# Block 0's front rebuilt: pooling means as band products on TensorE, modulation strips spread over four stages

## The chip, the core and the metric

The kernel runs on one core of a Trainium2 chip. The metric is the device time of one execution in microseconds. Three runs of the kernel before took 2392.62, 2393.76 and 2395.36 us; the median is 2393.76 us.

## The reference, cut to what matters

The model has two blocks. Each has a mixer and a mixture of experts, and both take tokens that are normalised and modulated by rows computed from `c` and `c_ctx`. Block 0's mixer is a pooling mixer over 1024 latent and 256 context tokens of width 1024, all in fp32.

```python
mod_l = (silu_c @ mod_w[i] + mod_b[i])          # 6 parts of 1024: shift1, scale1, gate1, shift2, scale2, gate2
h = rms_norm(x) * (1 + scale1) + shift1
cs = jnp.pad(jnp.cumsum(h, axis=1), ((0, 0), (1, 0), (0, 0)))
lo, hi = jnp.clip(t - w // 2, 0, n), jnp.clip(t + w - w // 2, 0, n)     # w = 2, 4, 8, 16 by column group
pooled = (cs[:, hi] - cs[:, lo]) / (hi - lo) - h
y = jnp.einsum('bngc,gcd->bngd', pooled, w_pool).reshape(b, n, d) * scale
x = x + gate1 * y
aff = softmax(modulate(x, shift2, scale2) @ w_router)                   # 16 experts, each takes its top tokens
```

The window mean and the subtraction are linear in the tokens. A token's 1/rms is one number for each token, and the scale and shift are one number for each column.

## The kernel before, in words

Tokens stand in tiles of 128 (8 latent, 2 context), one token a partition; turned ("transposed") they stand with the column on the partition. The program is a row of stages, each a block in which the five engines run their own instruction lists and meet at its end. `mod_w` (24 MiB a block) is read in strips of 512 columns, two chunks of 1 MiB each, through a ring of four places, `raw`; a chunk may be issued when the chunk four before it has been used (`chunk_done`, a count). For each chunk TensorE makes products with two-column weights (L292). ScalarE copies the finished strip out of PSUM (L304), and TensorE turns it into columns (L279).

- Setup (`setup`), then `modulation_stage`: all twelve strips of block 0. The tokens are loaded by GpSimd's queue, a tile after every second chunk, and VectorE sums their squares when the last has landed (L413, L416).
- `norm_stage` "norm0a": scales each tile, turns it on TensorE, and ScalarE and VectorE write the modulated columns `ht`.
- `pool_gains` and `broadcast_rows` "rows0b": the row pool_scale * gate1 is spread over the partitions.
- `pool_stage`: VectorE makes the window sums by doubling, corrects the ends of each stream and subtracts (L1456 to L1478). GpSimd multiplies the weights by the gain row (L1505). TensorE multiplies in fp32 (L1496), VectorE adds to `x` (L1444). Four strips of block 1 run beside, in TensorE's order ahead of the mixer's products.
- "rows0c": six rows are spread.
- `norm_stage` "norm0b": sum of squares, root, modulated `h`, stored by SP to `h_lat` (L540) with a copy of `x` (L542). TensorE turns `h` (L668) and multiplies by the router with `w_router` as weights, 16 columns, and 128 token columns moving (L656). At the end the 16 x 1280 result is copied and turned into `logits` (L594, L679). SP issues four chunks of block 1's strips before the first store (L534).
- `choice_stage`: VectorE finds each expert's tokens in 16 rounds, and eight strips of block 1 run beside on TensorE: the products of strip j, then the turning of strip j - 1.
- The experts, then block 1, whose `norm_stage` "norm1b" has the same router code, for eight tiles.

Within a stage each engine keeps the order in which the code issues. fp32 products are two instructions each in the trace; products of fp32r operands are one.

Of the kernel before, what the change touches and what calls it, by code (L numbers as in the profile page):

```python
# [30 lines left out]
MOD_BESIDE_POOL = 4  # L31
# [6 lines left out]

PAD = 8
OFF_LAT = PAD  # L40
OFF_CTX = OFF_LAT + N_LAT + 2 * PAD
PADDED = OFF_CTX + N_CTX + PAD

# [13 lines left out]
class Core:  # L57


    def __init__(self, nc, io, stack):  # L60
# [33 lines left out]
        self.x_landed, self.lru_stored = lasting("x_landed"), lasting("lru_stored")  # L94
# [51 lines left out]
def pairs(engine, streams):  # L146


    yield 0, 0
    with engine.Fori(1, T_LAT // 2) as e:  # L150
        yield e, 0
    if streams == 2:
        yield T_LAT // 2, 1
# [20 lines left out]
def setup(core):  # L174

    nc, io = core.nc, core.io
    with ExitStack() as st:
# [5 lines left out]
        with core.block() as block:  # L183
            @block.sync
            def _(sp):
                sp.dma_start(rows[:], io["vecs"]).then_inc(rows_landed, 16)
                sp.dma_start(brows[:], io["mod_b"]).then_inc(rows_landed, 16)

# [16 lines left out]
            def _(dve):  # L205

# [14 lines left out]
class Modulation:  # L221
# [6 lines left out]
    BODY = 2  # L228

    def __init__(self, core, block, start=0, strips=6 * D // BANK):  # L230

        self.core, self.block, self.start, self.STRIPS = core, block, start, strips
        self.first = core.chunks
        core.chunks += 2 * strips

    def allocate(self, stack):

        core, block, start = self.core, self.block, self.start
        nc = core.nc
        self.row_banks = [stack.enter_context(nc.psum_tensor(f"mod{block}_{start}_rows{i}", [P, BANK], F32)) for i in range(2)]  # L240
        self.col_bank = stack.enter_context(nc.psum_tensor(f"mod{block}_{start}_cols", [P, BANK], F32))
        self.rows = [stack.enter_context(nc.sbuf_tensor(f"mod{block}_{start}_row{i}", [P, BANK], F32)) for i in range(2)]
        self.cleared = core.sem(f"mod_cleared{block}_{start}")
        self.copied = core.sem(f"mod_copied{block}_{start}")
        self.turned = core.sem(f"mod_turned{block}_{start}")
        self.ready = core.sem(f"mod_ready{block}_{start}")
        return self

    def strips(self, engine):

        for i in range(self.BODY):
            yield 0, i
        with engine.Fori(1, self.STRIPS // self.BODY) as e:
            for i in range(self.BODY):
                yield e, i

    def load(self, sp, early=None):

        w = self.core.io["mod_w"][self.block].rearrange("(h k p) (u m) -> p h k u m", p=P, h=2, m=BANK)
        for e, i in self.strips(self.core.nc.sync):  # L260
            if early is not None and early != isinstance(e, int):
                continue
            for h in range(2):
                load_chunk(self.core, sp, self.first + 2 * i + h, w[:, h, :, ds(e * self.BODY + (self.start + i), 1), :],
                           lambda place: place[:].rearrange("p (k u m) -> p k u m", k=KC // 2, u=1), e, 2 * self.BODY)

    def clear(self, dve):

        for bank in self.row_banks:
            self.core.nc.vector.memset(bank[:], 0.0).then_inc(self.cleared, 1)  # L270

    def products(self, pe):
        core, nc = self.core, self.core.nc

        def turn(i, count):

            pe.wait_ge(self.copied, count + 1)
            for c in range(BANK // P):
                last = nc.tensor.matmul(self.col_bank[:, ds(count * 8 + 2 * c, 2)], self.rows[i][:, c * P:(c + 1) * P],  # L279
                                        core.pick[:], start=True, stop=True)  # L280
            last.then_inc(self.turned, 1)

        pe.wait_ge(self.cleared, 2)
# [1739 lines left out]
```

## Time and profile before

| | us |
|---|---|
| median of three runs | 2393.76 |
| the profiled execution | 2394.39 |
| its span, first to last instruction | 2392.8 |
| setup and `modulation_stage` | 0 to 94 |
| norm0a, pool gains, rows0b | 94 to 126.7 |
| `pool_stage` | 126.7 to 208.2 |
| rows0c | 208.2 to 222.9 |
| norm0b | 222.9 to 273.2 |
| `choice_stage`, block 0 | 273.2 to 322.6 |
| norm1b | 1713.5 to 1744.9 |

The profile is of one execution, 0.63 us above the median. In its rows PE is TensorE's matmul pipe, PEld its weight loads, DVE VectorE, ACT ScalarE, POOL GpSimd and SP the engine that issues most DMAs. PEclk is the granted share of TensorE's 2.4 GHz, 0.50 being the level of 1.2 GHz. In the first 94 us the column reads 1.00 although a chunk's products take 1.89 us there, as they do later at 0.50, so it says nothing of that stretch.

### The profile page before, as it was taken

How to read it: one execution, taken by the hardware profiler on the slowest of the kernel's cores; microseconds unless marked ns; L12 is line 12 of the kernel's file. 1: busy time of each engine (PE TensorE's matmuls, PEld its weight loads, DVE VectorE, ACT ScalarE, POOL GpSimd, SP SyncE). 2: the span in 40 equal slices, each digit the busy share in tenths (PEclk: the TensorE clock that was granted, in tenths of full speed). 3: DMA queues.
4: the chain of work that ended last, by engine and by line, in shares of the span. 5: the costliest groups of instructions: out<-in, count | busy, mean ns of one | idle time of the engine just before them, and what ended most of it. 6: DMA issues, size and time to landing. Idle time of an engine off the chain costs nothing. (4 is left out here: it accounts for less than half of the span.)

```text
span 2392.8 us, 31583 instructions
## 1 busy us (share of the span) xinstructions
PE 2056.1 (86%) x11240; PEld 1684.2 (70%) x11240; DVE 1758.7 (73%) x2092; ACT 1249.9 (52%) x1278; POOL 312.0 (13%) x139
## 2 busy tenths in 40 slices
PE   6666779999999999999838899929819999999993
PEld 2334459988899998888726777718517888888882
DVE  1585868887788888877554786762578999999993
ACT  1302345555555555555365667640317777777772
POOL 0010002222223222222100111100000110111010
PEclk9978769999999999999958999969859999999996
DMA  9442697888778888878350212030249999999994
GB/s 349 162 159 92 265 322 255 270 259 263 256 243 267 269 272 266 265 252 266 95 158 14 62 31 97 36 123 27 97 174 378 388 394 404 391 391 400 398 356 158
DMA packets 253183, 557.85 MB, mean 233 GB/s; under 512 B 12271, under 2 KB 165063, under 8 KB 228551
## 3 DMA queue, kind: packets, MB, share of 16 engines
q1 hardware_dynamic: 239783, 509.92, 58.9%
q0 software_dynamic: 13344, 47.19, 7.2%
q8 instruction: 34, 0.56, 0.1%
q14 instruction: 22, 0.18, 0.0%
HBM read 510.93 MB, written 46.14 MB: 233 GB/s over the span
## 5 line engine op out<-in xcount | busy, mean ns | idle before, releaser
L945 PE MATMUL moe_gu<-moe_x,moe_w_hi 128*128 128x320 f32 x2048 | 527.2, 343 | 0.9 <-DVE moe_x L1043 0.9
L1036 DVE TENSOR_TENSOR moe_w_lo<-raw,moe_w_hi 128x2048 fp32r<-128x2048 f32 x192 | 437.7, 2287 | 67.0 <-ACT moe_w_hi L990 67.0
L945 PE MATMUL moe_gu<-moe_x,moe_w_lo 128*128 128x160 f32 x2048 | 452.5, 241 | 0.0
L945 PEld LDWEIGHTS moe_gu<-moe_x,moe_w_lo 128*128 128x128 f32 x2048 | 380.2, 191 | 0.6
L945 PEld LDWEIGHTS moe_gu<-moe_x,moe_w_hi 128*128 128x128 f32 x2048 | 368.6, 189 | 2.5 <-DVE moe_x L1043 1.1
L990 ACT ACTIVATE moe_w_hi<-raw 128x2048 fp32r<-128x2048 f32 x192 | 364.7, 1909 | 3.8 <-PEq L107 3.8
L1332 DVE TENSOR_TENSOR moe_w_lo<-raw,moe_w_hi 128x2048 fp32r<-128x2048 f32 x128 | 289.5, 2286 | 18.5 <-ACT moe_w_hi L1292 18.2
L1292 ACT ACTIVATE moe_w_hi<-raw 128x2048 fp32r<-128x2048 f32 x128 | 245.3, 1918 | 94.4 <-PEq L107 40.0
L963 PE MATMUL moe_y_sum<-moe_w_hi,moe_h 128*128 128x512 f32 x512 | 201.5, 394 | 0.0
L907 POOL DMA_INDIRECT x_lat<-moe_y,index_t x16 | 89.2, 5574 | 665.1 <-DVE moe_y_ctx L1077 665.1
L1332 DVE TENSOR_TENSOR moe_w_lo<-row_raw,moe_w_hi 128x2048 fp32r<-128x2048 f32 x64 | 146.4, 2289 | 27.3 <-ACT moe_w_hi L1292 27.3
L1017 ACT ACTIVATE moe_part<-moe_gu 128x320 f32<-128x320 f32 x128 | 56.2, 439 | 192.8 <-PE moe_gu L945 192.8
L1292 ACT ACTIVATE moe_w_hi<-row_raw 128x2048 fp32r<-128x2048 f32 x64 | 122.6, 1917 | 29.4 <-PE moe_y_sum L1258 17.2
L963 PEld LDWEIGHTS moe_y_sum<-moe_w_hi,moe_h 128*128 128x128 f32 x512 | 96.2, 188 | 39.0
L292 PE MATMUL mod_rows<-raw,silu_c 128*2 128x512 f32 x384 | 84.8, 985 | 44.1 <-DMA raw<-in_mod_w 43.9
L1258 PE MATMUL moe_y_sum<-moe_w_hi,moe_h_hi 128*128 128x512 f32 x256 | 102.3, 400 | 2.9 <-issue 2.9
L1258 PE MATMUL moe_gate_sum<-moe_w_hi,moe_x_hi 128*128 128x512 f32 x256 | 102.0, 398 | 2.4 <-DVE moe_x_lo L1339 2.4
L970 PE MATMUL moe_y_ctx_sum<-moe_w_lo,moe_h 128*32 128x512 f32 x256 | 101.0, 395 | 0.0
L1258 PE MATMUL moe_y_sum<-moe_w_hi,moe_h_lo 128*128 128x512 f32 x256 | 100.8, 394 | 0.0
L1258 PE MATMUL moe_y_sum<-moe_w_lo,moe_h_hi 128*128 128x512 f32 x256 | 100.8, 394 | 0.0
L970 PE MATMUL moe_y_ctx_sum<-moe_w_hi,moe_h 128*64 128x512 f32 x256 | 100.3, 392 | 0.0
L1258 PE MATMUL moe_gate_sum<-moe_w_lo,moe_x_hi 128*128 128x512 f32 x256 | 100.2, 392 | 0.0
(277 smaller groups left out, 4124.2 us busy)
## 6 DMA issues: line engine op xcount, KB each, us to landing
raw<-in_moe_w_up SPq DMA_DIRECT2D x126, 1024.0 KB, 6.8
raw<-in_moe_w_gate SPq DMA_DIRECT2D x98, 1024.0 KB, 7.0
raw<-in_moe_w_down SPq DMA_DIRECT2D x96, 1024.0 KB, 6.6
raw<-in_mod_w SPq DMA_DIRECT2D x48, 1024.0 KB, 10.4
row_raw<-in_moe_w_down SPq DMA_DIRECT2D x32, 1024.0 KB, 7.2
row_raw<-in_moe_w_gate SPq DMA_DIRECT2D x30, 1024.0 KB, 7.7
raw<-in_lru_w_in SPq DMA_DIRECT2D x8, 1024.0 KB, 9.2
x<-in_x POOLq DMA_DIRECT2D x8, 512.0 KB, 6.6
```

The costliest lines, as they stand in the source:

```text
L292: last = nc.tensor.matmul(self.row_banks[i][rows, :], core.silu_c[:, GROUPS * h + q, :], core.raw[at % RING][:, BANK * q:BANK * (q + 1)], ...
L907: nc.gpsimd.indirect_dma_start(to, bass.IndirectOffsetOnAxis(ap=index, axis=0), add[:], None, compute_op=ALU.add).then_inc(added_s, 16)
L945: last = nc.tensor.matmul(out[:, 0:cols * slots], w[at][:, col:col + P], x[:, k, 0:cols, :], start=k == 0 and n == 0, stop=k == KC - 1 and ...
L963: last = nc.tensor.matmul(y_sum[c][:], a, b, start=k == 0 and n == 0, stop=k == KC - 1 and n == 2)
L970: last = nc.tensor.matmul(y_ctx_sum[0:rows * SLOTS_CTX, BANK * c:BANK * (c + 1)], a, b, start=k == 0 and n == 0, stop=k == KC - 1 and n == 1)
L990: nc.scalar.activation(w_hi[s % PLACES][:], core.raw[(first + s) % RING][:], ACT.Copy).then_inc(hi_done, 1)
L1017: nc.scalar.activation(part[j % 2][:], gu_view(j, 1), ACT.Copy).then_inc(part_done, 1)
L1036: nc.vector.tensor_tensor(w_lo[s % PLACES][:], core.raw[(first + s) % RING][:], w_hi[s % PLACES][:].bitcast(F32), ALU.subtract).then_inc(c ...
L1258: last = nc.tensor.matmul(sums[:, n, :], a[:, k, :], w[:, cols], start=k == 0 and m == 0, stop=k == KC - 1 and m == 2)
L1292: nc.scalar.activation(w_hi[place][:], ring.raw[(static(e, t) + LEAD) % ring.PLACES][:], ACT.Copy)\
L1332: nc.vector.tensor_tensor(w_lo[place][:], ring.raw[(static(e, t) + LEAD) % ring.PLACES][:], w_hi[place][:].bitcast(F32), ALU.subtract).the ...
```

## The change

The front of block 0 is written anew.

- `setup` issues the loads of all tokens, and of a table `band` (128 x 1716, host-made constants: for each window and each kind of tile, first, middle or last, the averaging weights with the identity subtracted), ahead of every strip.
- `window_stage` replaces `modulation_stage`, norm0a and VectorE's sums. ScalarE sums squares as tiles land, VectorE scales ten copies of the band by 1/rms, and TensorE multiplies each 128 x 128 piece of `x` as weights with the band of its tile, in fp32: ten tiles in 12 pieces of 7 to 143 columns for each of the eight column blocks k, onto zeros written by three fp32r products. The sums come out turned. ScalarE and VectorE split them, times the scale column, into `p_hi` and `p_lo`; the shift only matters at the ends of the streams and is added there. Six strips (scale1, shift1, gate1) stand between.
- `pool_stage` makes the mixer's product in fp32r, three passes (hi hi, hi lo, lo hi), by tile; the gain row multiplies the result on VectorE; ScalarE sums squares for the next norm. Six strips beside.
- norm0b gets `rstd` ready made. Four strips of block 1 stand beside its tiles 1, 3, 5 and 7; ScalarE issues the chunk loads that follow each. The router is multiplied the other way round, in norm1b too: the turned tokens are the 128 x 128 weights and the 16 router columns move, straight into `logits`.
- `choice_stage` has the remaining eight strips of block 1, each turned before the next one's products. A strip now has one PSUM bank in place of two.
- `pairs` is unrolled in all norm stages.

```diff
 def setup(core, x, band):
+                sp.dma_start(band[:], io["band"]).then_inc(core.band_landed, 16)
+                for n in range((T_LAT + T_CTX) // 2):
+                    src, at = (io["x"][0], 2 * n) if 2 * n < T_LAT else (io["ctx"][0], 2 * n - T_LAT)
+                    sp.dma_start(x[:, 2 * n:2 * n + 2, :], src.rearrange("(t p) d -> p t d", p=P)[:, at:at + 2, :])\
+                      .then_inc(core.x_in_landed[n], 16)
...
-class Modulation:
+class Strips:
+    def product(self, pe, j):
+        core, nc = self.core, self.core.nc
+        if j == 0:
+            pe.wait_ge(self.cleared, 1)
+        wait(pe, self.copied, j)
+        for h in range(2):
+            at = self.first + 2 * j + h
+            landed(core, pe, at)
+            for q in range(GROUPS):
+                rows = slice(GROUP_ROWS * q, GROUP_ROWS * q + 2)
+                last = nc.tensor.matmul(self.row_bank[rows, :], core.silu_c[:, GROUPS * h + q, :],
+                                        core.raw[at % RING][:, BANK * q:BANK * (q + 1)], start=h == 0, stop=h == 1)
+            last.then_inc(core.chunk_done, 1)
+    def turn(self, pe, j, finished=0):
+        pe.wait_ge(self.copied, j + 1)
+        for c in range(BANK // P):
+            last = self.core.nc.tensor.matmul(self.col_bank[:, at:at + 2], self.row[:, c * P:(c + 1) * P], self.core.pick[:],
...
 def norm_stage(...)      # scalar
+                    if e * 2 + i in strip_of:
+                        j = strip_of[e * 2 + i]
+                        beside.copy_out(act, j)
+                        if j + 2 < len(beside.numbers):
+                            beside.load(act, j + 2)
+                        else:
+                            ahead.load(act, j + 2 - len(beside.numbers))
...                       # tensor
-                        last = nc.tensor.matmul(by_expert_sum[0:EXPERTS, ds((e * 2 + i) * P, P)], w_router[:, k, :],
-                                                ht[i][:, k, :], start=k == 0, stop=k == KC - 1)
+                        last = nc.tensor.matmul(logits[:, (e * 2 + i) * EXPERTS:(e * 2 + i + 1) * EXPERTS], ht[i][:, k, :],
+                                                w_router[:, k, :], start=k == 0, stop=k == KC - 1)
...
+                    if t - 1 in strip_of:
+                        beside.turn(pe, strip_of[t - 1])
+                    if t in strip_of:
+                        beside.product(pe, strip_of[t])
...
 def choice_stage(...)
-                    beside.products(pe)
+                    for j in range(len(beside.numbers)):
+                        beside.product(pe, j)
+                        beside.turn(pe, j)
...
+def window_stage(core, x, rstd, band, w_pool, p_hi, p_lo, mod, ahead, first):
+                def window_sums(k):
+                    wait(pe, lo_done, 2 * (k - 1))
+                    wait(pe, ends_made, 4 * (k - 1))
+                    for b, n in enumerate((BANK, BANK, N_CTX)):
+                        nc.tensor.matmul(sums[k % 2][:, BANK * b:BANK * b + n], zeros[:],
+                                         zeros[:].unsqueeze(1).to_broadcast([P, n // P, P]), start=True, stop=False)
+                    for i, (t, _, at, col, n) in enumerate(pieces):
+                        if k == 0:
+                            pe.wait_ge(band_scaled, t + 1)
+                        last = nc.tensor.matmul(sums[k % 2][:, at:at + n], x[:, t, k * P:(k + 1) * P],
+                                                scaled[t][:, k // 2, col:col + n], start=False,
...
+                window_sums(0)
+                window_sums(1)
+                chunk_done(core, pe, first)
+                strip(0)
+                strip(1)
+                window_sums(2)
+                strip(2)
+                window_sums(3)
+                window_sums(4)
+                strip(3)
+                window_sums(5)
+                window_sums(6)
+                strip(4)
+                window_sums(7)
+                strip(5)
...                       # scalar: copy_out 0 and 1, turned_hi 0 and 1, copy_out 2, turned_hi 2 and 3, ...
+                def turned_hi(k):
+                    act.wait_ge(summed, k + 1)
+                    for s, cols in enumerate((lat, ctx)):
+                        nc.scalar.activation(p_hi[:, k, cols], sums[k % 2][:, cols], ACT.Identity, scale=scale(k, s))\
+                          .then_inc(hi_done, 1)
...
 def pool_stage(...)
+                for t in range(tiles):
+                    wait(pe, scaled, t - 1)
+                    for g in range(len(WINDOWS)):
+                        for kk in range(2):
+                            for m, (a, w) in enumerate(((hi, w_hi), (hi, w_lo), (lo, w_hi))):
+                                last = nc.tensor.matmul(y[t % 2][:, g // 2, cols], a, w[:, of], start=kk == 0 and m == 0,
+                                                        stop=kk == 1 and m == 2)
+                    last.then_inc(product, 1)
+                    if t < 2:
+                        spread_row(t)
+                    if t - 1 in strip_of:
+                        mod.turn(pe, strip_of[t - 1])
+                    if t in strip_of:
+                        mod.product(pe, strip_of[t])
```

In TensorE's list the first stage after setup began, before, with the products of a strip (`mod_0_rows` is the strip's PSUM bank, `raw` the ring):

```order
L292 MATMUL mod_0_rows<-raw,silu_c 2x512 [waits raw_landed0,mod_cleared0_0]
L292 MATMUL mod_0_rows<-raw,silu_c 2x512 x3
L292 MATMUL mod_0_rows<-raw,silu_c 2x512 [waits raw_landed1]
L292 MATMUL mod_0_rows<-raw,silu_c 2x512 x3
L292 MATMUL mod_0_rows<-raw,silu_c 2x512 [waits raw_landed2]
```

Now, in the middle of that stage, the band products of one column block (`win_sums`) follow a turned strip, after a wait for VectorE's part of the block two before:

```order
L285 MATMUL mod_1_cols<-pick,mod_1_row 128x2 [waits mod0_1_copied]
L285 MATMUL mod_1_cols<-pick,mod_1_row 128x2 x3
L1399 MATMUL win_sums<-win_zeros 128x512 [waits win_ends_made,win_lo_done]
L1399 MATMUL win_sums<-win_zeros 128x512
L1399 MATMUL win_sums<-win_zeros 128x256
L1404 MATMUL win_sums<-win_scaled,x 128x136
L1404 MATMUL win_sums<-win_scaled,x 128x143 x2
L1404 MATMUL win_sums<-win_scaled,x 128x135
L1404 MATMUL win_sums<-win_scaled,x 128x8
```

The strip's products no longer open the stage; the tokens do, and strips stand between column blocks. In norm0b TensorE's list now reads, for tiles 1 to 3 (`norm0b_turned` the turned tile, `logits` the router's product):

```order
L611 MATMUL norm0b_turned<-ident,norm0b_h 128x128 x7
L599 MATMUL logits<-w_router,norm0b_ht 128x16 [waits norm0b_out_hi,norm0b_out_lo]
L599 MATMUL logits<-w_router,norm0b_ht 128x16 x7
L269 MATMUL mod_1_rows<-raw,silu_c 2x512 [waits raw_landed1,mod1_1_cleared]
L269 MATMUL mod_1_rows<-raw,silu_c 2x512 x3
L269 MATMUL mod_1_rows<-raw,silu_c 2x512 [waits raw_landed2]
L269 MATMUL mod_1_rows<-raw,silu_c 2x512 x3
L611 MATMUL norm0b_turned<-ident,norm0b_h 128x128 [waits norm0b_out_hi,norm0b_out_lo,norm0b_h_ready]
L611 MATMUL norm0b_turned<-ident,norm0b_h 128x128 x7
L599 MATMUL logits<-w_router,norm0b_ht 128x16 [waits norm0b_out_hi,norm0b_out_lo]
L599 MATMUL logits<-w_router,norm0b_ht 128x16 x7
L285 MATMUL mod_1_cols<-pick,mod_1_row 128x2 [waits mod1_1_copied]
```

A strip's eight products and its turning have come between the tiles, and the router's products have 16 moving columns.

## Rows read from the trace of the kernel before

**Rows 1.** Windows by stage: busy us of each engine, PEclk, DMA share, GB/s.
```profile
5.00:94.00 89.00, 65.86 (x288) 23.91 (x288) 18.99 (x58) 10.18 (x16) 5.55 (x10) 1.00 0.92 342
94.00:126.70 32.70, 19.56 (x88) 13.46 (x88) 22.61 (x58) 17.09 (x42) 0.00 (x0) 0.84 0.00 1
126.70:208.20 81.50, 57.57 (x256) 37.88 (x256) 71.03 (x90) 2.39 (x4) 10.11 (x2) 0.81 0.33 117
208.20:222.90 14.70, 12.06 (x24) 5.11 (x24) 7.26 (x6) 6.14 (x6) 0.00 (x0) 0.88 0.00 0
222.90:273.20 50.30, 34.22 (x250) 27.01 (x250) 32.22 (x41) 20.63 (x41) 0.00 (x0) 0.83 0.77 294
273.20:322.60 49.40, 37.66 (x200) 13.98 (x200) 38.63 (x103) 6.40 (x10) 0.00 (x0) 0.65 0.88 311
1713.50:1744.90 31.40, 26.86 (x200) 21.30 (x200) 23.84 (x30) 13.78 (x27) 0.00 (x0) 0.88 0.67 268
```

**Rows 2.** Waits, 0 to 340 us: engine, line, released by: total us, times, longest.
```profile
DVE first_squares L416 <- DMA x<-in_ctx: 68.1, 1, 68.1
DVE norm0b_h L621 <- DMA h_lat<-norm0b_h: 8.6, 1, 8.6
DVE choice_lists L757 <- PE choice_out L790: 7.1, 1, 7.1
```

**Rows 3.** Timeline 4.9 to 13 us, first chunks: start, us, instructions, idle before.
```profile
5.08 7.72 SPq L138 DMA_DIRECT2D raw<-in_mod_w  x5
10.31 1.89 PE L292 MATMUL mod_rows<-raw,silu_c 128*2 128x512 f32 x8 [6.31 <-DMA raw<-in_mod_w]
12.94 1.03 PE L292 MATMUL mod_rows<-raw,silu_c 128*2 128x512 f32 x4 [0.74 <-DMA raw<-in_mod_w]
```

**Rows 4.** Lines by form, 0 to 340 us: busy us, mean ns, idle before.
```profile
L624 DVE TENSOR_TENSOR norm0b_h<-norm0b_h,rows 128x1024 f32<-128x1024 f32 x10 | 12.2, 1224 | 0.3
...
L555 ACT ACTIVATE norm0b_squares<-x 128x1024 f32 x6 | 6.3, 1048 | 0.0
...
L619 DVE TENSOR_SCALAR norm0a_h<-x,rstd 128x1024 f32 x6 | 4.5, 742 | 0.0
```

**Rows 5.** Timeline of TensorE, pool products of fp32, 256 columns.
```profile
196.36 10.60 PE L1496 MATMUL pool_out<-pool_scaled,ht 128*128 128x256 f32 x48 [1.74 <-DVE x L1444]
```

**Rows 6.** Timeline of TensorE, strips in the choice stage, 289 to 303 us.
```profile
291.06 1.87 PE L279 MATMUL mod_cols<-pick,mod_row 128*128 128x2 f32 x8
292.86 3.69 PE L292 MATMUL mod_rows<-raw,silu_c 128*2 128x512 f32 x16
...
298.28 3.47 PE L292 MATMUL mod_rows<-raw,silu_c 128*2 128x512 f32 x16
301.68 1.05 PE L279 MATMUL mod_cols<-pick,mod_row 128*128 128x2 f32 x8
```

**Rows 7.** Windows of TensorE: us, busy, PEclk, DMA share, GB/s.
```profile
290.00:294.00 4.00, 4.00 (x24) 0.50 1.05 388
212.50:222.00 9.50, 9.16 (x22) 0.99 0.00 0
```

**Rows 8.** Timeline of TensorE, fp32r products of 256 columns, first and last of 24.
```profile
1280.08 0.28 PE L1626 MATMUL lru_x_sum<-t_hi,lru_w_hi 128*128 128x256 f32 x1
...
1282.83 0.28 PE L1626 MATMUL lru_x_sum<-t_hi,lru_w_lo 128*128 128x256 f32 x1
```

**Rows 9.** Timeline of TensorE, norm1b, 1716 to 1745 us.
```profile
1716.91 1.97 PE L668 MATMUL norm1b_turned<-ident,norm1b_h 128*128 128x128 f32 x8 [0.62 <-DVE norm1b_h L624]
1718.81 3.14 PE L656 MATMUL norm1b_by_expert_sum<-norm1b_ht,w_router 128*16 128x128 f32 x16
1721.88 1.09 PE L668 MATMUL norm1b_turned<-ident,norm1b_h 128*128 128x128 f32 x8
1722.90 1.92 PE L656 MATMUL norm1b_by_expert_sum<-norm1b_ht,w_router 128*16 128x128 f32 x16
...
1744.12 0.67 PE L679 MATMUL logits<-ident,norm1b_by_expert 16*128 16x16 f32 x8 [1.10 <-ACT norm1b_by_expert L594]
```

More of the change, by code:

```diff
@@ L146, in pairs @@
 def pairs(engine, streams):
-    yield 0, 0
-    with engine.Fori(1, T_LAT // 2) as e:
+    for e in range(T_LAT // 2):
         yield e, 0
@@ L233, in __init__ @@
         self.first = core.chunks
-        core.chunks += 2 * strips
+        core.chunks += 2 * len(self.numbers)
     def allocate(self, stack):
[L238 to L242, printed above, removed]
@@ L322, with wait_ready @@
+    def wait_ready(self, eng, n):
+        eng.wait_ge(self.ready, sum(1 + (p in (1, 4)) for p in self.parts[:n]))
 class Decay:
@@ L647, in _ @@
                 copy_hi(*LAST)
+                if beside:
+                    for n in range(len(beside.parts)):
+                        beside.finish(dve, n)
             @blk.tensor
@@ L769, in _ @@
                 if beside:
-                    beside.finish(dve)
+                    for n in range(len(beside.parts)):
+                        beside.finish(dve, n)
             @blk.scalar
@@ L795, in _ @@
                 if beside:
-                    beside.load(sp, early=False)
+                    for j in range(2, len(beside.numbers)):
+                        beside.load(sp, j)
                 if ring:
@@ L1402, in pool_stage @@
+def pool_stage(core, x, rstd, w_pool, p_hi, p_lo, mod, ahead):
+    nc = core.nc
+    tiles = T_LAT + T_CTX
+    w_hi, w_lo = w_pool
+    strip_of = {t: t - 2 for t in range(2, 2 + len(mod.numbers))}
     with ExitStack() as st:
@@ L1420, in _ @@
             def _(sp):
[L1421 to L1424 removed]
+                for j in range(2, len(mod.numbers)):
+                    mod.load(sp, j)
+                for j in range(2):
+                    ahead.load(sp, j)
@@ new lines, in _ @@
+                for t in range(tiles):
+                    dve.wait_ge(product, t + 1)
+                    dve.wait_ge(row_made, stream(t) + 1)
+                    wait(dve, added, t - 1)
+                    nc.vector.tensor_tensor(change[t % 2][:], y[t % 2][:].rearrange("p n m -> p (n m)"), gain_row[:, stream(t), :],
+                                            ALU.mult).then_inc(scaled, 1)
+                    dve.wait_ge(scaled, t + 1)
+                    nc.vector.tensor_tensor(x[:, t, :], x[:, t, :], change[t % 2][:], ALU.add).then_inc(added, 1)
@@ L1512, in load_lru_chunk @@
+                for n in range(len(mod.parts)):
+                    mod.finish(dve, n)
+                dve.wait_ge(root, 1)
+                nc.vector.reciprocal(rstd, rstd).then_inc(rstd_ready, 1)
 def load_lru_chunk(core, sp, first, e, i):
```

537 lines of the change are left out of this document (274 added, 263 removed).

## The prediction

> **What bounds the kernel now.** I read the front by stage first. The windows [rows 1] show which engine is full in each stretch: from 5 to 94 us the DMA share is 0.92 at 342 GB/s and nothing else is, so 29 MiB of strips and tokens set that stage; from 94 to 126.7 no byte moves, and TensorE, VectorE and ScalarE take turns; from 126.7 to 208.2 VectorE is busy 71.0 of 81.5 us with window sums; in norm0b TensorE has 34.2 and VectorE 32.2 of 50.3; in the choice stage VectorE has 38.6 and TensorE 37.7 of 49.4. The waits [rows 2] say what ends late: VectorE stands 68.1 us for the last tokens while strips load, 8.6 us in norm0b for a store, and 7.1 us at the end of the choice for TensorE's last strips. So the front's 322.6 us are a chain of stages with different bounds. The change takes apart the first three, and makes TensorE do more in almost all. The question becomes TensorE's price for each piece and the clock it has.
>
> **Prices of TensorE's pieces.** An fp32 instruction of 256 columns takes 10.60 / 48 = 0.221 us in a dense run [rows 5]; an fp32r product of 256 columns starts every (1282.83 - 1280.08) / 23 = 0.120 us [rows 8]. A turning (eight instructions with 128 x 128 weights and two columns) takes 1.80 us start to start at the low level and 1.05 us at the high one, 0.225 and 0.13 for each instruction: a floor for anything with full weights. A strip's products take 3.63 us (292.86 to 296.49) at the low level [rows 6], so about 1.85 at the high. Turning a tile takes 1.90 or 1.02 us, the router's old product 3.07 or 1.9 us [rows 9].
>
> **Window stage.** The tokens come first: from about 2 us (estimate) the queue has the band, 0.84 MiB, and 5 MiB of tokens at 12.94 - 10.31 = 2.63 us a MiB, behind 5.23 - 2.63 = 2.6 us of latency [rows 3]: landed at 20.0. Two squares of 1.05 us with their read-out are left, 2.6. Root, reciprocal and a function table have no close row; I take 1.9 (0.5 to 3). The first band is scaled in 0.742 x 572 / 1024 = 0.41 us [rows 4]. TensorE starts at 25.0. A column block is 12 fp32 pieces, 24 instructions: ten pieces near 140 columns cost 0.12 us an instruction by [rows 5], below the floor of 0.13, so 3.1 us; the zeros, 1280 columns of fp32r, 0.6; together 3.7 at the high level and 6.9 at the low. This shape stands in no row; its ends are 3.0 and 6.9. TensorE has been idle, so I price the first two at 6.9 and 5.3 and the other six at 3.7: 34.4 us. A strip is products, ScalarE's copy of 0.6 with hops of 0.15, and a turning, in series: 3.65 or 6.2 us, and I take the middle, 4.9, six times: 29.6. The third block waits for the scale column, ScalarE's pass and VectorE's pass of the first, 4.7. Behind the last strip stand one more pass of each and the ends, 5.5. Sum 25.0 + 34.4 + 29.6 + 4.7 + 5.5 = 99 us, bounds 88 (all high) and 131 (all low). The 14 MiB of pool weights and strips beside need 37 us of DMA and hide; four places in the ring let the loads run two strips ahead.
>
> **Pool stage.** 240 fp32r products at 0.120 are 28.8 us; spreading two gain rows 8 x 0.44 = 3.5; six strips without the copy, which ScalarE makes under other products, 2.9 each, 17.4; head and last tile (two passes of 1.22, a square, a root) 4.9. All high 54.6, all low about 99. TensorE is dense here, so near the first: 58. VectorE's 2 x 1.22 a tile lies under TensorE's 2.9. The two stages end at 157 where the old ones ended at 208.2: **-51**. The six rows of rows0c stay, 14.7.
>
> **norm0b.** ScalarE no longer sums squares, and no chunk is queued on SP ahead of the first store, so the 8.6 us wait goes. But what is late next is TensorE. The router's product now has 128 x 128 weights, 16 instructions at 0.225 or 0.13: 3.6 or 2.1 us. Two tiles with a strip are 2 turned tiles, 2 router products, a strip's products and its turning; between products and the next router product TensorE waits, as ScalarE stands behind the chunk, copies it and issues two loads before it copies the tile: 3.8 + 7.2 + 3.6 + 1.8 + 0.4 = 16.8 us at the low level, 2.0 + 4.2 + 1.85 + 1.05 + 1.2 = 10.3 at the high. VectorE's pace is 6.4 for two. Four pairs at the middle, 13.6, make 54.4; before them 11.4 (two tiles and a router product, low), behind them 4.4: 70 us against 50.3, **+20**, bounds 55 and 84. DMA has 18 MiB here, 47 us, so it is covered at either end.
>
> **Choice stage.** Eight strips as before, but each turned before the next products, so ScalarE's copy is no longer covered: 6.2 us at the low level, where DMA brings one every 5.4 (298.28 - 292.86). VectorE already waits 7.1 for the last, so each microsecond counts. A third at the high level gives 5.7 instead of 5.3: **+3.5** (0 to +8).
>
> **norm1b.** Same router code, no strips. At the high level a tile is 1.0 + 2.1, under VectorE's 3.3, and the copy and turning at the end (L594, L679) go: -2. At the low level TensorE sets the pace: from 1718.8, eight router products of 3.6 and six tiles of 1.90, plus 0.6, end at 1759.6 instead of 1744.8: +14.8. Which? Before, the level rose in the router's first product at 1721, which moved 128 columns without a pause. The new product moves 16. The nearest row is the turning: between 290 and 294 TensorE is busy 4.00 of 4.00 us with turning and strip products and the clock is 0.50 [rows 7]; in rows0c, with dense products of 512 columns, it is 0.99. So I take the low level here, **+14.8**, and a half-way mix in norm0b. The Trainium skill, "TensorE: Matmul & The Clock Gate", section "What's actually happening", says that a monitor sets the clock by how busy TensorE has recently been, and the default is the lower level. Read as plain busy time, a norm1b in which TensorE never pauses would run at the high level; this trace's row at 290 us speaks against that reading. By that rule the time would be the first rival's.
>
> **Sum.** -51.2 + 20 + 3.5 + 14.8 = -12.9. The profiled execution, 2392.8 of span and 1.6 around it, goes from 2394.4 to 2381.5; the median of runs, 2393.8, to 2381.
>
> **Rivals.**
> 1. The router's products keep the clock. For it: TensorE would hardly pause. Against: the row at 290. norm0b then takes 55 and norm1b ends 2 us early: 2381 - 15 - 17 = 2349.
> 2. norm0b runs low throughout, 84 us: 2395, no change. For it: strips and router products both moved few columns; against: the turned tile behind a strip's products makes a dense stretch.
> 3. Slower: strips between the column blocks and tiles keep TensorE at the low level in the first two stages too. Window stage 18 us and pool stage 18 us longer than I priced: 2417. It decides from a joint 13 us. For it: the strips' rows at 0.50; against: full products of 143 and 256 columns stand around them, and the pool products before held 0.81 although they paused for VectorE.
> 4. That the tokens don't come first or the strips starve for DMA: the ring and the queue rule it out within a few microseconds, no share of its own.
>
> **Chances.** The forecast 0.48, from 2372 to 2390; rival 1 0.22, rival 2 0.15, rival 3 0.15. What a measurement of this kernel can tell from no change is about 0.2%, 4.8 us. Faster: nearly all of the forecast's share and rival 1's, 0.69; within 0.2%: rival 2 and a rim, 0.16; slower 0.15. The likeliest one's own range is 2368 to 2392; to hold the time 8 in 10 it must reach rival 1 and into rival 3: 2345 to 2408.
>
> **What would show it.** In the profile after: TensorE's first `win_sums` product near 25 us, pool stage starting near 99 and ending near 157; the fourth or fifth column block's 24 instructions in about 3.1 us; norm0b near 70 us with TensorE nearly always busy and no wait on `h_lat`; norm1b with 1.97 us a turned tile and PEclk near 0.5. I am wrong if norm1b keeps its length, if the window stage ends beyond 115, or if VectorE or a DMA is what norm0b waits for.

## The result, and the profile after

| | us |
|---|---|
| before, median of 4 runs | 2393.35 (2392.62 to 2395.36) |
| changed, median of 4 runs | 2358.53 (2357.91 to 2359.21) |
| changed / before | 0.9853, 95% interval 0.9836 to 0.9870 |
| forecast | 2381, range 2345 to 2408 |
| profiled execution, span | 2357.6, before 2392.8: -35.2 |

The kernel became faster by nearly three times the forecast gain, 34.8 us instead of 12.9. The time lies in the range and the direction was right, but the size was wrong. The windows by stage of the changed kernel (length; busy us and instructions of PE, PEld, DVE, ACT and POOL; granted clock, DMA share, GB/s) answer to [rows 1]: window stage, pool stage, rows0c, norm0b, choice stage, norm1b.

```profile
24.50:88.70 64.20, 49.47 (x357) 38.48 (x358) 26.87 (x79) 15.87 (x23) 0.00 (x0) 0.91 0.70 244
88.70:145.20 56.50, 51.84 (x392) 40.34 (x392) 28.05 (x32) 16.77 (x29) 0.00 (x0) 0.95 0.63 224
145.20:161.90 16.70, 13.54 (x24) 5.55 (x24) 7.62 (x8) 6.14 (x6) 0.00 (x0) 0.80 0.00 0
161.90:231.90 70.00, 63.92 (x336) 49.93 (x336) 31.22 (x34) 7.96 (x15) 0.00 (x0) 0.60 0.75 272
231.90:283.30 51.40, 39.63 (x200) 15.99 (x200) 36.52 (x92) 6.37 (x10) 0.00 (x0) 0.60 0.88 305
1669.20:1713.60 44.40, 40.65 (x193) 40.18 (x193) 25.21 (x35) 14.36 (x28) 0.00 (x0) 0.50 0.51 201
```

The table has two halves. In the first two rows TensorE runs high (0.91, 0.95), busy 49.5 of 64.2 us in the window stage and 51.8 of 56.5 in the pool stage. In norm0b and norm1b it is as full as in the pool stage (63.9 of 70.0, 40.7 of 44.4), but at 0.60 and 0.50, and there the change costs time.

The ledger, cut at the places of the table ahead of the change (the parts are rounded):

| | before | changed | difference | forecast | miss |
|---|---|---|---|---|---|
| to the end of the pool stage | 208.2 | 145.1 | -63.1 | -51.2 | -11.9 |
| rows0c | 14.7 | 16.1 | +1.4 | 0 | +1.4 |
| norm0b | 50.3 | 70.7 | +20.4 | +20 | +0.4 |
| choice stage, block 0 | 49.4 | 53.4 | +4.0 | +3.5 | +0.5 |
| to the experts' first product | 13.5 | 12.7 | -0.8 | 0 | -0.8 |
| norm1b, first turning to the choice's first | 33.5 | 44.4 | +10.9 | +14.8 | -3.9 |
| recurrent stage | 291.7 | 287.5 | -4.2 | 0 | -4.2 |
| norm1a | 82.6 | 81.4 | -1.2 | 0 | -1.2 |
| all other stages | 1648.9 | 1646.3 | -2.6 | 0 | -2.6 |
| span | 2392.8 | 2357.6 | -35.2 | -12.9 | -22.3 |

So the pool stage, norm0b and the choice came out close, and three things did not: the window stage (-10.3 of the first row), norm1b (-3.9), and 8 us in stages where I had priced nothing. The timeline of TensorE in the window stage of the changed kernel shows the first (start, duration, line, instructions, in brackets the idle time ahead and what ended it):

```profile
24.55 5.50 PE L1404 MATMUL win_sums<-win_scaled,x 128*128 128x136 f32 x24 [15.62 <-DVE win_scaled L1494]
...
30.48 2.97 PE L1404 MATMUL win_sums<-win_scaled,x 128*128 128x136 f32 x24
33.38 1.90 PE L269 MATMUL mod_rows<-raw,silu_c 128*2 128x512 f32 x16
35.99 1.05 PE L285 MATMUL mod_cols<-pick,mod_row 128*128 128x2 f32 x8 [0.72 <-ACT mod_row L276]
36.98 1.90 PE L269 MATMUL mod_rows<-raw,silu_c 128*2 128x512 f32 x16
...
45.05 1.41 PE L1399 MATMUL win_sums<-win_zeros 128*128 128x512 f32 x3 [4.41 <-DVE win_ends L1480]
46.26 4.82 PE L1404 MATMUL win_sums<-win_scaled,x 128*128 128x136 f32 x24
51.01 1.90 PE L269 MATMUL mod_rows<-raw,silu_c 128*2 128x512 f32 x16
...
55.20 2.98 PE L1404 MATMUL win_sums<-win_scaled,x 128*128 128x136 f32 x24
```

A strip takes 36.98 - 33.38 = 3.60 us, its products 1.90 where the prediction read 3.63 start to start from [rows 6], and the other five take 3.5 to 3.7. The first block took 5.50 and the third, behind the 4.41 us wait, 4.82; the others 2.97.

### The profile page after: what moved, and what is told of

It is laid out like the page before. It is cut to its first block and busy times, and to the rows that moved or that the text cites. A ratio compares the mean times of both kernels' runs of the same rounds, so it can differ in the third digit from the quotient of the medians.

```text
span 2357.6 us, 31200 instructions
## 1 busy us (share of the span) xinstructions
PE 2058.0 (87%) x11442; PEld 1730.1 (73%) x11442; DVE 1707.5 (72%) x2029; ACT 1254.4 (53%) x1264; POOL 295.9 (13%) x127
## 5 line engine op out<-in xcount | busy, mean ns | idle before, releaser
L1209 PE MATMUL moe_gate_sum<-moe_w_hi,moe_x_lo 128*128 128x512 f32 x256 | 100.5, 392 | 0.0
```

Of the source, the lines that this page charges most:

```text
L1209: last = nc.tensor.matmul(sums[:, n, :], a[:, k, :], w[:, cols], start=k == 0 and m == 0, stop=k == KC - 1 and m == 2)
```

## The experiments

Each time is a median of four runs, if nothing else is said, and each kernel has a profile. Stage lengths compared between kernels are taken between the same two instructions (norm0b: first `norm0b_h` to the choice's first clear; choice: from there to its lists), 70.7 and 50.8 us in the changed kernel, 49.6 and 46.2 in the one before.

### norm1b with the old router product

```diff
-  matmul(logits[:, 16 columns of tile], ht[i][:, k, :], w_router[:, k, :])
+  matmul(by_expert_sum[0:16, 128 columns of tile], w_router[:, k, :], ht[i][:, k, :])   # block 1 only
```

> The changed kernel with one thing undone: in norm1b (block 1 alone) the router's product has again the tokens as its 128 moving columns and w_router (16 columns) as weights, with the copy and eight small turnings at the end; norm0b and all else as changed. Theory A (16 moving columns keep TensorE at its low level in norm1b): TensorE rises in the first router product, a product takes 1.9 us instead of 3.27 start to start, norm1b shrinks from 44.4 us (first turned tile to the choice's first turning) to the 33.5 it had before, and the time falls by 10.9 us to about 2347.6. Rival B (norm1b grew because its pairs are written out or because TensorE entered it at another level): it keeps 40 us or more, and the time stays within 3 us of 2358.5.

2347.06 us (2346.28 to 2347.68), norm1b 32.9. The expected 2347.6 and theory A; all other stages stayed within 1 us. The form of the product costs 11.5 us by itself.

### The kernel before with the new router product

```diff
-  matmul(by_expert_sum[0:16, ds(t * 128, 128)], w_router[:, k, :], ht[i][:, k, :])
+  matmul(logits[:, ds(t * 16, 16)], ht[i][:, k, :], w_router[:, k, :])
```

> The kernel before with one part of the change alone: the router's product in norm0b and norm1b has 128 x 128 weights and 16 moving columns, and the logits come out as the choice wants them. Theory A (this form holds TensorE low and makes it the bound): norm1b +10.9 us as in the changed kernel; norm0b without strips goes from VectorE's 6.4 us for two tiles to TensorE's 2 x (1.76 + 3.27) = 10.1, which over four pairs is +14 us less about 2 for the end and less what of the 8.6 us wait for the store it covers, so +4 to +14; in all 2408 to 2418. Rival B (norm0b's 20 us came from its strips, not from the router): norm0b keeps 50 us within 2, and the time is 2404 or less.

2417.67 us (2413.90 to 2423.03), ratio 1.0105 (1.0077 to 1.0133). In the profile norm0b went from 49.6 to 62.5 (+12.9), norm1b from 33.5 to 44.3. Theory A. The window of its norm0b, no strip in it:

```profile
224.80:287.30 62.50, 50.81 (x240) 50.25 (x240) 33.89 (x41) 18.92 (x38) 0.00 (x0) 0.50 0.61 235
```

TensorE is busy 50.8 us at 0.50 where VectorE has 33.9. Without strips the form costs norm0b 12.9 us of the changed kernel's +21. That does not leave 8 us to the strips as such: the run with both products in the old form (below) shows that the two parts don't simply add up.

### The kernel before with its pairs written out

```diff
-    yield 0, 0
-    with engine.Fori(1, T_LAT // 2) as e:
+    for e in range(T_LAT // 2):
         yield e, 0
```

> The kernel before with one part of the change alone: the pairs of tiles of every norm stage are written out instead of looped over. My ledger of the profiles has 8.7 us of the gain in places that I had priced at nothing: 1.2 in the experts of block 0, 1.5 in norm1a, 4.3 in the recurrent stage, 0.9 in the last experts. Theory A (writing out saves loop steps): norm1a 1 to 2 us shorter, norm0b and norm1b 0 to 2 each, in all 2389 to 2393. Theory B (these microseconds are the places at which TensorE's clock happened to fall, and differ between any two executions): norm1a as before within 0.5 us, and the recurrent stage differs from the kernel before by up to 4 us although not one instruction of it changed.

2388.90 us over ten runs (2385.68 to 2397.60), ratio 0.9984 (0.9970 to 0.9998): a small gain, between 0.5 and 7 us. norm1a 81.8 for 82.6, norm0b 48.4 for 49.6, norm1b 32.4 for 33.5: theory A for about 3 us, with norm1a at 0.9 a little under its 1 to 2. And theory B beside it: the recurrent stage took 288.0 us with not one instruction of it changed. The windows of the recurrent stage, first the kernel before:

```profile
1293.90:1585.50 291.60, 241.07 (x1129) 199.12 (x1127) 208.04 (x171) 198.39 (x210) 42.98 (x24) 0.92 0.15 48
```

the kernel before with the new router product:

```profile
1307.90:1595.30 287.40, 237.23 (x1129) 196.34 (x1127) 208.03 (x171) 198.07 (x210) 42.97 (x24) 0.94 0.15 49
```

and the changed kernel with two strips earlier (below):

```profile
1245.60:1537.90 292.30, 242.66 (x1129) 200.49 (x1127) 208.11 (x172) 198.40 (x210) 42.91 (x24) 0.92 0.15 48
```

VectorE's and ScalarE's busy time is the same within 0.4 us; TensorE's busy time and clock differ. Both codes have executions of 287 to 288 and of 292; the longest was 294.0. So the 4.2 us by which the two profiles differ here are the draw of one execution and no gain of the change. The Trainium skill, "TensorE: Matmul & The Clock Gate", section "What's actually happening", says that the monitor's cycle does not restart with the kernel, so the place where the level changes shifts from run to run. The windows agree with a shift (granted clock 0.92, 0.94 and 0.92 for the same instructions); they don't show what causes it.

### Four strips of the window stage in a row

```diff
                 strip(1)
-                window_sums(2) ... strip(2) ... window_sums(7), strip(5)
+                for k in range(2, KC):
+                    window_sums(k)
+                for j in range(2, 6):
+                    strip(j)
```

> The changed kernel with the last four strips of the window stage moved behind its last column block, in a row; the work is the same. The prediction had priced a strip there at 4.9 us, half-way between the levels, and it took 3.6. Theory A (column blocks on both sides keep TensorE high, strips alone let it fall): of four strips in a row the first one or two take 3.6 us and the others about 6.1, +5 to +7.5; the scale passes of the last block then lie under strips, -3 to -4; the window stage ends 1 to 5 us later than at 88.7. Rival B (strips hold the high level by themselves; it was my price that had no ground): all strips take 3.6, and the stage ends 3 to 4 us earlier, near 85.

2364.20 us (2356.59 to 2366.31; the profile is of the fastest of the four), the window stage 92.3 for 88.7. The strips, from the timeline of this kernel:

```profile
69.94 1.90 PE L269 MATMUL mod_rows<-raw,silu_c 128*2 128x512 f32 x16
...
78.87 1.04 PE L269 MATMUL mod_rows<-raw,silu_c 128*2 128x512 f32 x8 [0.69 <-DMA raw<-in_mod_w]
...
86.90 1.87 PE L285 MATMUL mod_cols<-pick,mod_row 128*128 128x2 f32 x8 [0.72 <-ACT mod_row L276]
```

In its numbers it looks like theory A: the last strip's parts are at the low level. But the level fell only after TensorE had begun to wait for chunks (0.69 us in the third strip), which a row of strips asks for faster than they come. It did not tell the two apart, so the price was measured by itself:

### Six more strips that wait for no load

```diff
                 strip(5)
+                for m in range(6):
+                    # products of silu_c with x, ScalarE's copy, a turning into unused columns
```

> The changed kernel with six more strips behind the last one of the window stage, in a row: products over tokens that lie in SBUF (no load is waited for), ScalarE's copy and a turning, into columns that nobody reads. It measures the disputed price by itself. When four real strips stood in a row, the first two took 3.6 us and the last 6.2, but the third had waited for its chunks. Theory A (strips with nothing dense beside them let TensorE fall): the first one or two take 3.6, the others 6.1, 32 us or more for the six. Rival B (a strip that waits for no load holds the level that TensorE has; only waits lower it): all six take 3.6, together 21.6, and the stage ends 21 to 22 us less what of its tail they cover later, at 107.

Two runs, 2371.21 and 2372.30. All six start 3.60 us apart; the pool stage began at 109.1, 20.4 us later. The whole grew by only 13.2 us, for norm0b took 64.2 in this profile instead of 70.7. The last of them and the window of the row:

```profile
98.33 1.90 PE L1440 MATMUL mod_rows<-x,silu_c 128*2 128x512 f32 x16
100.94 1.05 PE L1445 MATMUL mod_cols<-pick,mod_row 128*128 128x2 f32 x8 [0.72 <-ACT mod_row L1486]
101.93 1.90 PE L1440 MATMUL mod_rows<-x,silu_c 128*2 128x512 f32 x16
```

```profile
92.00:103.00 11.00, 8.85 (x80) 3.94 (x76) 0.00 (x0) 1.79 (x3) 0.00 (x0) 1.00 0.01 1
```

Theory A falls: strips at the high level stayed there with no dense work beside them, for as long as the row went on. The same strips in the changed kernel's choice stage came in low:

```profile
236.14 3.59 PE L269 MATMUL mod_rows<-raw,silu_c 128*2 128x512 f32 x16
240.45 1.87 PE L285 MATMUL mod_cols<-pick,mod_row 128*128 128x2 f32 x8 [0.72 <-ACT mod_row L276]
242.25 3.59 PE L269 MATMUL mod_rows<-raw,silu_c 128*2 128x512 f32 x16
...
253.47 1.90 PE L269 MATMUL mod_rows<-raw,silu_c 128*2 128x512 f32 x16
```

Four of those eight took 6.11 us. The level rose once, in the third strip, and fell again at 261.7, behind waits for chunks. So a strip is priced at one level or the other, mostly the one that TensorE has when it comes.

In the changed kernel's norm0b strips did the reverse of what the prediction feared. Its second strip and what follows it:

```profile
186.86 3.43 PE L269 MATMUL mod_rows<-raw,silu_c 128*2 128x512 f32 x16
190.22 1.09 PE L611 MATMUL norm0b_turned<-ident,norm0b_h 128*128 128x128 f32 x8
192.13 2.46 PE L599 MATMUL logits<-w_router,norm0b_ht 128*128 128x16 f32 x16 [0.82 <-ACT norm0b_ht L507]
...
197.88 3.43 PE L599 MATMUL logits<-w_router,norm0b_ht 128*128 128x16 f32 x16
```

The router product behind each of the four strips took 2.11 to 2.46 us, those with no strip just before 3.40 to 3.43: the level rose over the strip's products and fell again in the 16-column products and the turnings. In the kernel before with the new router product, where no strip stands in norm0b, every one took 3.43 or 3.44.

### Both router products in the old form, strips in place

```diff
+            by_expert_sum = psum [P, 2 * BANK]      # tile t uses bank t % 2
+            act: by_expert[:, tile t] = by_expert_sum[0:16, bank t % 2]   # behind copy_lo
-                        matmul(logits[...16], ht[i][:, k, :], w_router[:, k, :])
+                        matmul(by_expert_sum[0:16, bank t % 2], w_router[:, k, :], ht[i][:, k, :])
```

> The changed kernel with the router's product in norm0b and norm1b again with the tokens as its 128 moving columns (two banks in turn, ScalarE copies each tile's 16 x 128 out, small turnings at the end); strips stay where the change put them. norm0b took 70.7 us as changed; the router's form alone had cost the kernel before 12.9 of them, so strips stand for about 8. Theory A (the form of the product is what makes norm0b long; with it back TensorE rises and a pair of tiles with a strip takes 9 to 11 us): norm0b 52 to 59, norm1b 33, in all 2329 to 2337. Rival B (the strips keep norm0b at the low level in either form: two turned tiles 3.8, two products 6.2, a strip 5.4, 15.4 a pair): norm0b 64 to 67, in all 2341 to 2345.

2333.71 us (2331.26 to 2343.42), norm0b 52.9, norm1b 35.2. Theory A. So with the strips in place the form costs norm0b 17.8 us (70.7 less 52.9), against 12.9 without them, and with the old form the strips and the rest of the change add only 3.3 to the 49.6 of the kernel before. The window of norm0b in this kernel:

```profile
161.80:214.70 52.90, 41.60 (x346) 30.95 (x346) 31.76 (x36) 10.79 (x25) 0.00 (x0) 0.94 0.94 358
```

The strips are still there, yet the clock is 0.94 where it was 0.60, and TensorE has 41.6 us where it had 63.9. The DMA share is 0.94 too: this stage is now near the loads' bound. VectorE waits 9.3 us in all for the `h_lat` store again.

### norm1b: the new form with 128 columns moved

```diff
-  matmul(logits[:, 16 columns], ht[i][:, k, :], w_router[:, k, :])
+  matmul(wide[:, tile, :], ht[i][:, k, :], w_router[:, k, :] repeated eight times)
```

> The changed kernel; in norm1b alone the router's product keeps its new form (the tokens as 128 x 128 weights), but moves w_router eight times over, 128 columns instead of 16, so that seven eighths of what it computes is thrown away; one copy at the end picks the logits. Theory A (it is the few moving columns that keep TensorE low, not the weights' size and not TensorE's idle time): TensorE rises in the first product or two, a product takes 1.9 us for eight times the columns instead of 3.27, norm1b goes from 44.4 to 33 to 35 us, in all 2347 to 2350. Rival B (128 x 128 weights, loaded anew for each instruction, are what holds the level): it stays low, norm1b 44 to 46, in all 2358 to 2360.

2346.35 us (2345.31 to 2349.33), norm1b 32.8. Theory A, and the clearest run of the study: eight times the work in TensorE's array, and 12 us less in all. First the changed kernel's norm1b (tile turned, product, tile turned):

```profile
1671.80 1.97 PE L611 MATMUL norm1b_turned<-ident,norm1b_h 128*128 128x128 f32 x8 [0.62 <-DVE norm1b_h L562]
1673.56 3.43 PE L599 MATMUL logits<-w_router,norm1b_ht 128*128 128x16 f32 x16
1676.83 1.96 PE L611 MATMUL norm1b_turned<-ident,norm1b_h 128*128 128x128 f32 x8
```

then this kernel's:

```profile
1670.88 2.56 PE L609 MATMUL norm1b_wide<-w_router,norm1b_ht 128*128 128x128 f32 x16
1674.20 1.09 PE L625 MATMUL norm1b_turned<-ident,norm1b_h 128*128 128x128 f32 x8 [0.76 <-DVE norm1b_h L566]
1675.13 1.95 PE L609 MATMUL norm1b_wide<-w_router,norm1b_ht 128*128 128x128 f32 x16
1677.45 1.09 PE L625 MATMUL norm1b_turned<-ident,norm1b_h 128*128 128x128 f32 x8 [0.37 <-DVE norm1b_h L566]
```

```profile
1667.00:1702.00 35.00, 25.89 (x195) 23.59 (x194) 25.83 (x39) 14.36 (x28) 0.00 (x0) 0.89 0.73 287
```

The size of the weights and the count of instructions are the same. With 16 columns a product takes 3.27 us start to start and the clock stays at 0.50 although TensorE is busy 40.65 of 44.40 us; with 128 columns it rises in the first product, a product takes 1.9, and TensorE even waits for VectorE (0.37 us a tile) at 0.89.

### Two strips earlier in the window stage

```diff
                 window_sums(0)
-                window_sums(1)
                 ...
                 strip(0)
                 strip(1)
+                window_sums(1)
                 window_sums(2)
```

> The changed kernel with the first two strips of the window stage between the first and the second column block instead of behind both. Theory A (the 4.4 us for which TensorE waits before the third block are the scale column and two passes over the first block, and TensorE's fall to the low level behind them costs another 2.3): the second block covers the passes, the wait shrinks to 1 us or less, the third block takes 3.5 instead of 6.0, the stage ends at 82 to 84 instead of 88.7, in all about 2353. Rival B (strip 1 has not landed: by 2.63 us a MiB its chunks are there at 31, so by little): TensorE waits for the chunks instead, and the stage ends at 87 or later.

2355.00 us (2351.81 to 2358.16). The stage ends at 84.6 for 88.7. Its timeline shows that the 4.41 us wait ahead of the third block is gone, and what came in its place:

```profile
30.48 1.90 PE L269 MATMUL mod_rows<-raw,silu_c 128*2 128x512 f32 x16 [1.04 <-DVE w_pool_lo L1497]
...
35.57 1.04 PE L269 MATMUL mod_rows<-raw,silu_c 128*2 128x512 f32 x8 [0.46 <-DMA raw<-in_mod_w]
...
39.08 4.43 PE L1404 MATMUL win_sums<-win_scaled,x 128*128 128x136 f32 x24
...
43.93 2.98 PE L1404 MATMUL win_sums<-win_scaled,x 128*128 128x136 f32 x24
```

Behind two short waits, 1.5 us in all, the second block still took 4.43 instead of 2.97. Theory A, a little short of its 82 to 84. The gain of 4.1 us is the best draw of this order: in three later kernels that keep it, the level fell earlier, inside the second strip, and the two of them with the rest of the stage unchanged ended it at 87.2 and 87.1.

### The choice's strips pipelined

```diff
+        row_banks, rows: two of each
                     for j in range(len(beside.numbers)):
                         beside.product(pe, j)
-                        beside.turn(pe, j)
+                        if j:
+                            beside.turn(pe, j - 1)
```

> The changed kernel with two row banks in the choice stage, so that a strip is turned behind the next strip's products as in the kernel before, and ScalarE's copy lies under TensorE. Theory A (eight times 0.72 us of TensorE standing still is what the choice stage gained over before): 5 us shorter, 45.8 instead of 50.8, in all about 2353.5. Rival B (DMA is the bound, a strip every 5.4 us): 2 us or less.

2355.98 us (2355.39 to 2356.75), the choice 45.8 for 50.8, as theory A has it. But the whole gained only 2.6, between the two theories: the choice stage of the changed kernel took 47.6 to 50.8 us in other kernels' profiles with the same code, so the profile of the changed kernel had a long one. VectorE's wait for the lists fell from 11.7 to 6.8 us, and TensorE's waits for chunks grew from 2.8 to 5.9.

### The three edits together, and two more steps

> The three edits together (the router's old form in both blocks, two strips earlier in the window stage, the choice's strips pipelined). If they are worth what each is alone and don't meet: 2329 to 2337 less 5 less 5, so 2319 to 2327. Rival: with norm0b shorter the strips' DMA (18 MiB, 47 us) becomes the bound in norm0b and the choice, and 5 to 8 us of it come back: 2327 to 2335.

2328.55 us (2324.05 to 2331.32), short of the expected 2319 to 2327. The choice is back at 48.3, for the loads: norm0b, shorter now, leaves less time for the chunks of the choice (its DMA share was 0.94 above). From its timeline:

```profile
226.61 1.89 PE L271 MATMUL mod_rows<-raw,silu_c 128*2 128x512 f32 x8 [3.01 <-DMA raw<-in_mod_w]
```

That is its rival, 2327 to 2335, in time and for about half in mechanism. The loads cost the choice 2.5 us against 45.8. Another 2.6 were lost in the window stage, which ended at 87.2 and not at 84.6: behind waits of 0.87 and 0.47 us the level fell inside the second strip. The next kernel therefore moves two strips to where DMA has room, the pool stage (share 0.63):

```diff
-  strips of pool stage (0: 4, 3, 5), norm0b (1: 1, 0), choice (1: 2, 3, 4, 5)
+  strips of pool stage (0: 4, 3, 5; 1: 1), norm0b (1: 0, 2), choice (1: 3, 4, 5)
```

> All three edits of before together, and two strips moved from the choice stage to the last two tiles of the pool stage (eight there, four in norm0b, six in the choice). Theory A (in the choice stage the strips' DMA is the bound, 5.4 us each, while in the pool stage 6 strips leave a third of it free): pool stage +6 to +7, choice 48.3 less 7 to 9, in all 2 us better than the 2328.5 of the three together, 2324 to 2329. Rival B (the choice falls to VectorE's 38.6 us of work and its list waits, or TensorE's low level sets it): choice -4 or less, and it loses 2 us, 2329 to 2333.

2323.51 us (2322.14 to 2326.68; the ranges of the two kernels overlap). Theory A: the pool stage 59.0 for 55.1, a smaller rise than the 6 to 7 us expected, the choice 39.8 for 48.3. Its window of the choice:

```profile
215.00:254.80 39.80, 28.94 (x152) 11.80 (x152) 36.05 (x92) 3.99 (x8) 0.00 (x0) 0.63 0.89 308
```

VectorE is busy 36.05 of 39.80 us, and its wait for the lists is down to 0.8: this stage has reached its own work. The last step:

```diff
-                strip(2)
-                window_sums(3)
+                mod.product(pe, 2)
+                window_sums(3)
+                mod.turn(pe, 2, finished=1)      # and so for strips 3 and 4
```

> The kernel of the eight strips beside the pool stage, and in the window stage the strips 2 to 4 are turned behind the next column block, so that ScalarE's copy lies under it. Theory A (TensorE stands 0.72 us for each): window stage 2.2 us shorter, in all 2 us less than the kernel of the eight strips. Rival B (ScalarE copies the row before a pass that the next block waits for, and VectorE's ends of the block set the pace): within 1 us of it.

2320.29 us (2318.16 to 2324.74), the window stage 85.1 for 87.1: theory A. Against the kernel before 0.9693 (0.9666 to 0.9721), the best of the study, and 38 us below the changed kernel.

## Why the forecast was wrong in size, step by step

- **Start of TensorE, 25.0.** Measured 24.55. The tokens came first, as drawn from [rows 3].
- **Column blocks, 34.4 us.** Measured 32.3 with the zeros. "3.1 us" for a fast one's 24 instructions was 2.97. I had two slow ones at 6.9 and 5.3; the slow ones were the first (5.3, its zeros issued ahead) and the third (6.0), behind the wait.
- **Strips, "I take the middle, 4.9, six times: 29.6". This is the step that failed.** They took 3.60 each, 21.6. It carries 8.0 of the 10.3 us by which the window stage ended early; with 3.60 a strip the forecast would have been 2373. The prediction gives no ground for the middle. Behind it stood the strips at 0.50 in [rows 6, 7], read as work that may hold TensorE low, as rival 3 says. The six extra strips show that it doesn't: they stay high when they come high. In the choice stage before, the strips of those rows came low; here TensorE was already high when the first strip came. Rival 3, slower by strips that keep TensorE low, falls with the same run.
- **Bounds of the window stage, 88 and 131.** The prediction's own terms give 25.0 + 8 x 3.7 + 6 x 3.65 + 4.7 + 5.5 = 86.7 with all at the high level and 127.6 with all at the low one. The measured 88.7 is near the first: all but two blocks ran high.
- **Wait before the third block, 4.7, and tail, 5.5.** Measured 4.41 and 6.0.
- **Pool stage, 58.** Measured 56.4, and in the trace dense at 0.95, as argued.
- **rows0c, unchanged.** It took 1.4 more. Both kernels begin it low behind a pause; the changed one stayed low for about 6 us, the one before for about 3. Why is open.
- **norm0b, 70 us, +20.** Measured 70.7. TensorE was what it waited for. The `h_lat` wait [rows 2] does not show, but the reason given for that is not borne out: with the faster router form and the same issue order it came back, 9.3 us, so in the changed kernel TensorE's longer work covered it. The half-way mix stands for a level that changed several times within each pair (0.60 over the stage). What brought the low level was the router's form, 12.9 us without strips and 17.8 with them; in between it rose over each strip's products. That it hit the number is partly luck: the same code took between 64.2 and 70.9 us in seven kernels' profiles.
- **Choice, +3.5.** Measured +4.0, by the mechanism named, with VectorE waiting 11.7 us for the lists instead of 7.1. It too varies, by 3 us, and the working was loose: a third of the strips at 3.65 and the rest at 6.2 make 5.35 us a strip, or 5.9 with the loads' 5.4 as a floor, not 5.7.
- **norm1b, the low level, +14.8.** The mechanism is right in each point (0.50, and it was predicted from the 16 moving columns) and the run with 128 columns shows it. The size was off by 3.9: I priced an instruction with full weights at the turning's 0.225 us, called that "a floor", and it took 3.27 / 16 = 0.204; and a turned tile took 1.76, not 1.90. The floor of one form was no floor of another.
- **The rest, 0.** 8.0 us less. Norm stages written out are about 1 of it in norm1a. 4.2 are the recurrent stage, which came out short by draw. The remaining 2.6, in small parts over several stages, stay open; they are within what one execution differs from another.
- **Rivals.** The measured 2358.5 is nearest to rival 1's 2349, but rival 1's mechanism, a router product that keeps the clock, did not happen: norm1b ran at 0.50. The time came there by the window stage. Rival 2, norm0b at the low level throughout in 84 us, did not come either: 70.7 at 0.60. The Trainium skill, "TensorE: Matmul & The Clock Gate", section "What's actually happening", ties the level to how busy TensorE has recently been; read as plain busy time that would have norm1b high, and the measurement decides against this reading: busy 40.65 of 44.40 us at 0.50, and 25.89 of 35.00 at 0.89.

So the profile misled me at one place: I took a level seen in one stage as a property of the work in it, and hedged in the middle between two levels, where a strip lies only when the level changes within it. What the change brought is larger than what it shows: undoing its router form alone gives 25 us (2358.5 to 2333.7).

## What to carry to other kernels

Each piece of TensorE's work here had two prices, and which one held went with what stood before it and around it. Price it at one level or the other for a named reason, and keep the two sums as two cases, in place of one sum in the middle. When two ways of writing a product are open, look at how many columns move in each instruction: of two forms with the same result, the one that moves 128 columns ran at the high level and the one that moves 16 at the low, and the turned tiles beside it went from 1.09 to 1.96 us. And when a stage's side work waits for loads, move it to a stage where the DMA share is low before making its own pipeline deeper: pipelining gave 2.6 us, moving two strips 5.0 (the choice 8.5 less, the pool stage 3.9 more).

## What the runs showed of the hardware that was not expected

- Eight times the columns through the array made norm1b 11.6 us shorter (44.4 to 32.8), at the same weights and count of instructions.
- A row of strips with a 0.72 us pause in each (busy about 8 of 10 us) held 1.00 for as long as it was tried, 22 us. In the choice stage, strips that began at 0.50 mostly stayed there, 6.1 us each, while in norm0b the work just behind each strip ran faster than the same work with no strip ahead of it.
- Behind a pause of 4.4 us, or two strips with waits of 1.0 and 0.5 in them, a dense block with its zeros took 2.4 and 1.6 us more.
- The recurrent stage, with the same instructions, took 287.4 to 294.0 us from one kernel's execution to the next, and norm0b with the same instructions 64.2 to 70.9. A single profile's stage is known to about that, though four whole runs of the changed kernel lay within 1.3 us.
